# First latent attention: three-pass scores, reordered transforms, and every fourth turned tile copied by VectorE

**Profile.** How to read it: one execution, slowest core, us unless ns; L and a number is a source line. 1 busy time by engine, 2 the same in 40 slices (tenths; PEclk the granted TensorE clock), 3 DMA queues, 4 the chain that set the end, 5 groups by cost and what they waited for, 6 DMA issues and landing times.

```text
span 1048.5 us, 19857 instructions
## 1 busy us (share of the span) xinstructions
PE 1030.3 (98%) x7794; PEld 943.7 (90%) x7794; DVE 808.5 (77%) x1438; ACT 548.9 (52%) x949; POOL 118.2 (11%) x140
## 2 busy tenths in 40 slices
PE   7999999999999999999999999999999999999998
PEld 2887798999999899889999999878866899999998
DVE  2689777878888788776878887799449678888886
ACT  4646766444434485665443445445347765454543
POOL 2200031000000057410000000400152020000000
PEclk9999999999999999999999999999999999999999
DMA  9973366889898624536978775498451075656551
GB/s 365 409 275 130 132 223 225 302 322 354 321 356 323 240 90 160 215 121 205 337 261 278 250 257 175 125 338 302 158 114 32 33 250 165 227 197 210 168 196 41
DMA packets 68883, 232.84 MB, mean 222 GB/s; under 512 B 12304, under 2 KB 12720, under 8 KB 68432
## 3 DMA queue, kind: packets, MB, share of 16 engines
q1 hardware_dynamic: 62784, 227.20, 61.1%
q0 software_dynamic: 5888, 3.73, 1.7%
q10 hardware_dynamic: 144, 1.05, 0.3%
HBM read 230.85 MB, written 1.05 MB: 221 GB/s over the span
## 4 chain that ended last, share of the span: by engine, by line
PE 92%; DVE 5%; DMA 2%; ACT 1%; issue 0%; SPq 0%; DVEq 0%; ACTq 0%
PE bank L1950 25%; PE bank L1952 25%; PE bank L1951 25%; PE bank L2514 3%; PE bank L2118 3%; PE bank L2127 2%; PE bank L2141 2%; DMA a_raw<-ada 2%; DVE w_lo L1218 1%; PE bank L2036 1%; PE bank L2007 1%; DVE big L1320 1%; PE bank L1977 1%; PE bank L2397 1%; DVE a_raw L1272 1%; DVE h_lo L1328 1%
## 5 line engine op out<-in xcount | busy, mean ns | idle before, releaser
L1950 PE MATMUL bank<-h_hi,w_hi 128*128 128x256 f32 (+2 forms) x1408 | 404.0, 287 | 4.1 <-DVE h_lo L1328 3.5
L1952 PE MATMUL bank<-h_hi,w_lo 128*128 128x256 f32 (+2 forms) x1408 | 399.7, 284 | 0.0
L1951 PE MATMUL bank<-h_lo,w_hi 128*128 128x256 f32 (+2 forms) x1408 | 399.2, 284 | 0.0
L1218 DVE TENSOR_TENSOR w_lo<-w_raw,w_hi 128x1024 fp32r<-128x1024 f32 x271 | 327.5, 1231 | 61.4 <-ACT w_hi L717 61.2
L717 ACT CAST w_hi<-w_raw 128x1024 fp32r<-128x1024 f32 x271 | 275.3, 1045 | 52.8 <-PE bank L1952 50.9
L1950 PEld LDWEIGHTS bank<-h_hi,w_hi 128*128 128x128 f32 x1408 | 265.5, 189 | 10.8 <-issue 5.9
L1951 PEld LDWEIGHTS bank<-h_lo,w_hi 128*128 128x128 f32 x1408 | 266.0, 189 | 1.4 <-issue 0.2
L1952 PEld LDWEIGHTS bank<-h_hi,w_lo 128*128 128x128 f32 x1408 | 266.1, 189 | 1.1
L1950 PE MATMUL bank<-g_hi,w_hi 128*128 128x256 f32 x528 | 148.7, 282 | 0.1
L1952 PE MATMUL bank<-g_hi,w_lo 128*128 128x256 f32 x528 | 148.6, 281 | 0.0
L1951 PE MATMUL bank<-g_lo,w_hi 128*128 128x256 f32 x528 | 148.6, 281 | 0.0
(11 more groups left out here) (217 smaller groups left out, 1233.0 us busy)
## 6 DMA issues: line engine op xcount, KB each, us to landing
w_raw<-weights SPq DMA_DIRECT2D x281, 512.0 KB, 4.7
a_raw<-ada SPq DMA_DIRECT2D x140, 512.0 KB, 5.4
vals<-ada SPq DMA_DIRECT2D x4, 512.0 KB, 8.9
a_raw<-rpb POOLq DMA_DIRECT2D x9, 224.0 KB, 13.9
bias<-rpb POOLq DMA_DIRECT2D x7, 224.0 KB, 7.6
xT<-xt SPq DMA_DIRECT2D x1, 1024.0 KB, 8.4
big<-ctx SPq DMA_DIRECT2D x1, 1024.0 KB, 14.2
big<-ctx ACTq DMA_DIRECT2D x1, 1024.0 KB, 6.4
```

Of the source, the lines that this page charges most:

```text
L1218: nc.vector.tensor_tensor(w_lo[:, s, :], w_raw[:, s, :], w_hi[:, s, :].bitcast(fp), SUB)\
L1950: nc.tensor.matmul(out, a_hi, b_hi, start=start, stop=False)
L1951: nc.tensor.matmul(out, a_hi, b_lo, start=False, stop=False)
L1952: return nc.tensor.matmul(out, a_lo, b_hi, start=False, stop=stop)
```

**Starting point.**

- time, median of 3 runs: 1050.37 us (1049.84 to 1050.81)
- profiled execution, its own time: 1050.3 us
- span of the profile: 1048.5 us
- TensorE (PE) busy: 1030.3 us, 98%
- VectorE (DVE) busy: 808.5 us, 77%
- ScalarE (ACT) busy: 548.9 us, 52%
- GpSimd (POOL) busy: 118.2 us, 11%
- DMA: 222 GB/s mean
- chain of waits that ended last, by engine: PE 92%, DVE 5%, DMA 2%, ACT 1%

**Computes.**

```python
def latent_attention(q, k, v, k_ctx, v_ctx):
    ...
    scale = dq ** -0.5

    def block(qi):                                   # 128 queries
        s = jnp.einsum('bqhd,bhkd->bhqk', qi, kt).astype(jnp.float32) * scale
        p = jax.nn.softmax(s, axis=-1).astype(vt.dtype)
        return jnp.einsum('bhqk,bhkd->bqhd', p, vt)
...
def fourier_mix(u):
    ...
    y = jnp.fft.fft2(ug, axes=(1, 3), norm='ortho').real
...
o = jnp.concatenate([latent_attention(q, k, v, k_c, v_c), fourier_mix(u[..., EVEN_KV_END:])], axis=-1)
mix = o @ a_w_out[j]
...
x = x + g1 * mix
```

**Change tried.** The first attention's scores become three-pass products: ScalarE writes rounded high parts of queries and keys, VectorE the low parts, into parts of the arrays `h_hi`, `h_lo`, `g_hi`, `g_lo` and into weight slots 0 to 2 of the ring. The split of the fourth weight block of the output projection (slot 0) moves from the fifth turn of the loop over heads to the last. The first `dft2` gets bank 6 and comes ahead of the first scores, the second between the scores, and the exponentials, maxima, sums and low parts around them are put in a new order. Of the first attention's 16 turned tiles VectorE now copies four (every fourth), as the later attention's loop already did. The new arrays and semaphores and the places of the tiles:

```diff
--- before.py
+++ after.py
@@ -289,6 +289,10 @@
         q_lo = [g_lo[:, 0, :], g_lo[:, 1, :], h_lo[:, 6, T:2 * T]]
         rot2 = work[:, 2560:3072]
         vals0 = vals[:, :, 512:1024]
+        keys_hi = [(h_hi, h_lo)[h // 4][0:QK, 2 * (h % 4):2 * (h % 4) + 2, T:2 * T] for h in range(MLA_H)]
+        keys_lo = [(w_hi, w_lo)[h // 4][0:QK, 1 + h % 4 // 2, 512 * (h % 2):512 * (h % 2 + 1)] for h in range(MLA_H)]
+        quer_lo = [(w_lo, w_hi)[n][0:QK, 0, :].rearrange("p (h t) -> p h t", h=4) for n in range(2)]
+        quer_hi = [h_lo[0:QK, h, 0:T] for h in range(4)] + [g[0:QK, n, :] for g in (g_hi, g_lo) for n in range(2)]
 
         sgate = work[:, 0:512].rearrange("p (b t) -> p b t", b=2)
         confp = vals[:, 0:2, :].rearrange("p a b -> p (a b)")[:, 0:CG * 288].rearrange("p (g t) -> p g t", g=CG)
@@ -360,6 +364,7 @@
         k_summed, k_scaled, k_done, quer_ready = (
             sem("key_squares_whole"), sem("key_scales_ready"), sem("key_rows_done"), sem("queries_turned"))
         usq_ready, unit_ready, head_ready = sem("unit_sq"), sem("unit_gained"), sem("head_ready")
+        quer_hi_ready, quer_lo_ready, keys_lo_ready = sem("queries_hi"), sem("queries_lo"), sem("keys_lo")
         row_sq, rows_summed, row_scaled = sem("row_unit_sq"), sem("row_unit_summed"), sem("row_unit_scaled")
         nmax_ready, exp_ready, rinv_ready, pT_ready, pv_done, o_copied, o_normed = (
             sem("nmax_ready"), sem("exp_ready"), sem("row_sums_inverted"), sem("probT_ready"), sem("pv_done"),
@@ -440,18 +445,18 @@
             place_tile(("v0", t), (3, 0, 1, 7)[t], (v_ready, t + 1), None if t < 3 else used(W_UV))
         def place_keys(first):
             for n, b in enumerate((3, 2, 4, 5)):
-                place_tile(("ktr", first + n), b, (head_ready, first + n + 1))
+                place_tile(("ktr", first + n), b, (keys_lo_ready, first + n + 1))
 
         place_keys(0)
         for g in range(FN_T):
-            place_tile(("dft2", g), (3, 2, 4, 5)[g], (o_lo, g + 1))
+            place_tile(("dft2", g), (6, 3, 2, 4)[g], (o_lo, g + 1))
         place_keys(4)
 
         def turned_by(name, at0, n):
 
-            if name == "na" and n % 4 == 3:
-                return pT_other, n // 4 + 1
-            return pT_ready, at0 + n + 1 - ((n + 1) // 4 if name == "na" else 0)
+            if n % 4 == 3:
+                return pT_other, (at0 + n) // 4 + 1
+            return pT_ready, at0 + n + 1 - (at0 + n + 1) // 4
 
         def place_attention(name, heads, at0, o0):
             for n in range(2 * heads):
@@ -854,8 +859,10 @@
                             exponential(name, at0, query_scale, n)
                         if n >= 2:
                             turned(n - 2)
-                    if 1 <= j <= LEAD:
+                    if 1 <= j < LEAD:
                         split_to(w_next + j - 1)
+                    if j == (LEAD if name == "na" else heads - 1):
+                        split_to(w_next + LEAD - 1)
                     if j >= 4 and j % 2 == 0:
                         out_hi(j // 2 - 2)
                     if j >= 3 and j % 2:
@@ -1048,9 +1055,19 @@
             key_unit(2)
             key_root(1)
             key_unit(3)
+            def query_hi(half):
+
+                act.wait_ge(quer_ready, 4)
+                if half == 0:
+                    nc.scalar.copy(h_lo[0:QK, 0:4, 0:T], querT[0:QK, 0:4, :]).then_inc(quer_hi_ready, 1)
+                    return
+                for n, g in enumerate((g_hi, g_lo)):
+                    nc.scalar.copy(g[0:QK, :, :], querT[0:QK, 4 + 2 * n:6 + 2 * n, :]).then_inc(quer_hi_ready, 1)
+
             for n in range(4):
                 query_copy(n)
             key_root(2)
+            query_hi(0)
             key_root(3)
             warm(ACT.Exp)
             act.wait_ge(inv_ready, STAT_ORDER.index("kv") + 1)
@@ -1061,15 +1078,20 @@
             def key_copy(h):
 
                 b = wait_tile(act, ("ktr", h))
-                nc.scalar.activation(keysT[0:QK, h, :], b[0:QK, :], ACT.Copy, scale=pc("k_gain")[0:QK, :]).then_inc(head_ready, 1)
+                nc.scalar.activation(keys_hi[h], b[0:QK, :].rearrange("p (a t) -> p a t", a=2), ACT.Copy, scale=pc("k_gain")[0:QK, :]).then_inc(head_ready, 1)
 
             for h in range(4):
                 key_copy(h)
             mq0 = STATS["mq", 0][0]
             inverse_of = lambda n: stat[:, mq0 + row_of(n):mq0 + row_of(n) + 1]
-            for n in range(PROBS):
+            fourier_hi(0)
+            for n in range(2):
                 exponential("mla", 0, inverse_of, n)
-            for g in range(FN_T):
+            fourier_hi(1)
+            for n in range(2, PROBS):
+                exponential("mla", 0, inverse_of, n)
+            query_hi(1)
+            for g in range(2, FN_T):
                 fourier_hi(g)
             for h in range(4, MLA_H):
                 key_copy(h)
@@ -1408,7 +1430,7 @@
                 if name == "na":
                     biased_maxima(0)
                 for j in range(heads):
-                    if name == "na" and j >= 2 and j % 2 == 0:
+                    if j >= 2 and j % 2 == 0:
                         turned(2 * j - 1)
                     if name == "na" and j + 1 < heads:
                         biased_maxima(2 * j + 2)
@@ -1417,16 +1439,17 @@
                         maximum(name, 2 * j + 3)
                     if j % 2:
                         row_sums(j // 2)
-                    if 1 <= j <= LEAD:
+                    if 1 <= j < LEAD:
                         split_to(w_next + j - 1)
+                    if j == (LEAD if name == "na" else heads - 1):
+                        split_to(w_next + LEAD - 1)
                     if j >= 3 and j % 2:
                         out_normed(j // 2 - 1)
                     if name == "mla" and j >= 4 and j % 2 == 0:
                         out_lo(j // 2 - 2)
                     if name == "mla":
                         sum_mod_blocks(1)
-                if name == "na":
-                    turned(2 * heads - 1)
+                turned(2 * heads - 1)
                 if name == "mla":
                     out_lo(heads // 2 - 2)
                 out_normed(heads // 2 - 1)
@@ -1746,11 +1769,45 @@
                 if t < 3:
                     key_sums(t + 1)
                 key_scale(t)
-            sum_mod_blocks(4)
-            for n in range(4):
+            def query_low(half):
+
+                if half == 0:
+                    dve.wait_ge(quer_hi_ready, 1)
+                    nc.vector.tensor_tensor(quer_lo[0], querT[0:QK, 0:4, :], h_lo[0:QK, 0:4, 0:T].bitcast(fp), SUB)\
+                        .then_inc(quer_lo_ready, 1)
+                    return
+                for n, g in enumerate((g_hi, g_lo)):
+                    dve.wait_ge(quer_hi_ready, n + 2)
+                    heads = slice(4 + 2 * n, 6 + 2 * n)
+                    nc.vector.tensor_tensor(quer_lo[1][:, 2 * n:2 * n + 2, :], querT[0:QK, heads, :], g[0:QK, :, :].bitcast(fp), SUB)\
+                        .then_inc(quer_lo_ready, 1)
+
+            def key_low(h):
+
+                b = wait_tile(dve, ("ktr", h))
+                dve.wait_ge(head_ready, h + 1)
+                nc.vector.scalar_tensor_tensor(
+                    out=keys_lo[h].rearrange("p (a t) -> p a t", a=2), in0=b[0:QK, :].rearrange("p (a t) -> p a t", a=2),
+                    scalar=pc("k_gain")[0:QK, :], in1=keys_hi[h].bitcast(fp), op0=MUL, op1=SUB).then_inc(keys_lo_ready, 1)
+
+            query_low(0)
+            for h in range(4):
+                key_low(h)
+            fourier_lo(0)
+            sum_mod_blocks(1)
+            for n in range(2):
                 maximum("mla", n)
-            for g in range(FN_T):
-                fourier_lo(g)
+            sum_mod_blocks(1)
+            fourier_lo(1)
+            for n in range(2, 4):
+                maximum("mla", n)
+            query_low(1)
+            fourier_lo(2)
+            sum_mod_blocks(1)
+            fourier_lo(3)
+            for h in range(4, MLA_H):
+                key_low(h)
+            sum_mod_blocks(1)
             attention("mla", MLA_H, 0, 4, W_OUT0)
             add_mod_biases(sums_before(6))
             project_out(0, W_OUT0)
@@ -2115,8 +2172,11 @@
                     b = write_tile(pe, (name, "sc", n))
                     q, k = rows(2 * (j // 2) + n % 2)
                     t = j % 2
-                    nc.tensor.matmul(b[:, :], q[:, t * P:(t + 1) * P], k, start=True, stop=True)\
-                        .then_inc(full_of((name, "sc", n)), 1)
+                    if name == "mla":
+                        ins = split3(b[:, :], *(a[:, t * P:(t + 1) * P] for a in q), *k, True, True)
+                    else:
+                        ins = nc.tensor.matmul(b[:, :], q[:, t * P:(t + 1) * P], k, start=True, stop=True)
+                    ins.then_inc(full_of((name, "sc", n)), 1)
 
             def attention(name, heads, at0, rows, values, values_ready, begun):
 
@@ -2158,7 +2218,9 @@
```

(18 more changed lines are left out.)

**Predicted.** TensorE narrowly set the loop's pace, VectorE sharing the limit; TensorE's savings become waits. 3.1 us late at the last maximum and about 2 us of tail gave +5, shaded to +4: 1054.5 us, between 1049.0 and 1058.5.

**After the run.** New time over old: 1.0071, so slower.

The changed kernel takes 1057.74 us (median of 4 runs, 1057.17 to 1058.48) against 1050.23 us for the kernel before (1049.84 to 1050.81): the ratio is 1.0071, 95% interval 1.0054 to 1.0089, so it is slower by about 7.5 us. The profiled execution took 1057.18 us with a span of 1055.4 us; the span grew by 6.9 us.

What follows compares the result with a forecast made beforehand.

Steps and rivals of the forecast that it cites:

- TensorE's saving: Score tiles in the loop: six split matmuls cost 1.44 us against 1.82 per pair, eight pairs give back about 3.0 us.
- The first transform: On TensorE: the first transform fills a wait of 0.7 us.
- Ahead of the loop: VectorE before the loop: low parts of 4.9 and 2.4 us, gaps of 6.3 us; first loop maximum about 2.4 us later.
- In the loop: VectorE up to the last maximum: three turned copies add 1.8 us, the moved split removes 1.15; 3.1 us late.
- The tail: After the loop's last maximum: last turned tile behind split, output product and sums on VectorE, about 2 us more.
- The shading: Start of the output projection: the sum of +5 us was shaded to +4.
- the projection after it: Output projection after the attention: runs TensorE without gaps, so nothing there gives the late start back.
- The strongest other side: VectorE's waits vanish, TensorE stays the limit, 3.0 + 0.7 us arrive whole: 1046.7 us; faster by over 0.2% given 0.15.

**Why the direction was right and the size too small.**

**The main cause is VectorE's time in line.** The change gives VectorE some 10 us more to do (10.4 us of busy time), in the stage from 97 to 147 us, where it had only some 6 us of gaps ahead of the loop over heads and none in the loop until 137 us. With the 12 modulation sums of that stage cut short, the changed kernel takes 1050.27 us and the kernel before 1050.56: the loss of 7.5 us is gone, with all the rest of the change in place. The cut frees VectorE of about as much as the change put on it (11.4 us of busy time in that stretch of the kernel before), so it shows on which engine the loss arises, and not which part of the change makes it. The same cut in the kernel before is worth nothing, so VectorE was not what set the time there, but it had no room left either. Share of busy time did not show that: over 97 to 147 us TensorE was at 49.30 of 50 us and VectorE at 38.47. The Trainium skill (Perfetto Trace Analysis, Identifying the Most-Contended Engine) takes the engine with the highest share of busy time as the most contended one, and asks for other measures where TensorE's headroom is judged; with the change VectorE does have the highest share in this stretch (44.75 us against 41.27 for TensorE). Before it, the share gave no sign of how little room VectorE had; its missing idle time inside the loop, from 114 to 137 us, did.

**TensorE's saving: right in kind, a little too large, and of no use.** The prediction read 1.82 us for a pair of score tiles and 1.44 us for the split pair, 3.0 us for eight pairs. Measured: 1.58 us for the split pair, and 2.43 instead of 2.74 us together with the turning ahead of it, so about 2.5 us for eight. The first transform did fill the wait ahead of the first scores: TensorE goes from the last turned key at 98.63 us into it at 98.85. Both went into waits. In the kernel with the sums cut, where VectorE is free, the output projection starts at 139.48 us against 140.25, so of the 2.5 us less than a third reaches the end even there, behind a wait of 1.30 us for the last copy.

**Ahead of the loop: right in kind, too small.** The prediction set 7.3 us of added low parts against VectorE's 6.3 us of gaps, let 1.4 us of these stay as waits, and so had the first row maximum of the loop come 2.4 us late. It came 3.27 us late (117.34 against 114.07), with 2.10 us of waits: that is 0.7 of the missing 0.87 us, and the remainder is the work itself, 7.5 us and not 7.3. VectorE waits there for ScalarE's rounded high parts, and TensorE for banks that VectorE hands back late (1.40 and 0.83 us). With the low parts cut to single columns, 5.7 us less work, the maximum came only 1.67 us earlier, because VectorE's waits for ScalarE grew from 2.10 to 6.36 us. What else makes that maximum late was not taken apart run by run; two blocks of sums also stand right ahead of it now, and with the sums cut and all low parts in place it came at 113.61.

**In the loop: right.** Three copies of 0.60 us less the moved split of 1.15 us were to add 0.65 us up to the last maximum; 0.51 us were measured (3.78 less 3.27).

**The tail: right in kind, too small.** It was put at about 2 us, for the split, an output product and a block of sums ahead of the last turned copy, and was 2.91 us: the moved split also waits 1.24 us for ScalarE's high part, which the sum had no term for, and holds up the copy behind it. With that one copy moved ahead of the split the wait of 2.69 us ahead of the last weighing disappeared, the tail came down from 8.65 to 5.98 us (5.74 before the change), and the kernel took 1055.83 us. So both terms that came out too small, ahead of the loop and in the tail, lack waits of VectorE for ScalarE's high parts.

**The shading was wrong.** The sum stood at +5 us and was cut to +4 without a row that asked for it. The trace gives 3.27 + 0.51 + 2.91 = 6.69 us, and the projection after it gave nothing back, as was said. The times differ by 7.5 us; the profiled execution by 6.9 us. Where the rest of the median comes from stays open; the falls of the clock told of below are one candidate.

**The strongest other side fell.** It let VectorE's waits vanish in the new order and TensorE stay the limit, for 1046.7 us. Even with VectorE freed of the sums the kernel only came level with the one before.

**Which part weighs most.** Of the parts taken out by themselves, the four turned copies: with ScalarE doing them again the changed kernel took 1053.62 us (ratio 1.0025 against 1.0071), and put alone into the kernel before they cost 2.7 us (1053.49 against 1050.78). They weigh in twice, on VectorE's queue in the loop, where taking them out saved 1.78 us from the first to the last maximum, and through the last copy in the tail. Without them the changed kernel still takes 2.8 us more than the one before; three-pass scores and the new order were not tried alone. The gains and losses of the single parts overlap and don't add up.

**What to carry to other kernels.**

Look for the second engine that has no idle time in the stage, even at a low busy share over a longer stretch: what is put on that one is paid for (in this loop 0.51 us for 0.65 us of added work; ahead of it, where there were gaps, 3.27 us for 7.5), and what the first engine saves turns into waits. An instruction's place in the queue counts as much as its length: one 0.6 us copy behind a split and a sum held TensorE for 2.69 us. And don't shade a sum that rows carry towards zero without a row for it.

**What was not expected of the hardware.**

TensorE can lose its clock behind the new waits ahead of the loop; it did in two of three profiles with the same waits. In the profile of the kernel with the turned copies back on ScalarE (columns: PE, PEld, DVE, ACT, POOL busy, granted clock, DMA share, GB/s):

```profile
110.00:112.00 2.00, 0.64 (x4) 0.39 (x4) 2.00 (x5) 1.25 (x4) 0.00 (x0) 1.00 0.04 12
112.00:114.00 2.00, 1.55 (x8) 1.48 (x9) 1.72 (x5) 0.76 (x2) 0.00 (x0) 0.51 0.36 100
114.00:116.00 2.00, 2.00 (x12) 1.96 (x11) 1.53 (x3) 1.66 (x4) 0.00 (x0) 0.64 0.40 162
```

TensorE was busy for 0.64 of 2 us, and then the granted clock was 0.51, the lower of its two levels (1.2 of 2.4 GHz), and 0.64 as it returned to full. With the last copy moved ahead of the split the same two stretches showed 0.57 and 0.58. The first loop maximum came at 118.25, 0.91 us later than in the profile of the change; 0.27 us of that lag were there at the maximum before it (107.71 against 107.44), so 0.64 us arose in this stretch. In the profile with the last copy moved it is 0.64 us as well (0.83 less 0.19). In the profile of the change TensorE had the same 0.64 us of work from 110 to 112 and kept the full clock; there the clock had been low between 20 and 28 us (granted 0.70 and 0.87 in two stretches of 4 us), which cost nothing by 97 us: the turning of the keys starts at 97.06, against 97.07 before the change. The stretch from 110 us there:

```profile
110.00:112.00 2.00, 0.64 (x4) 0.39 (x4) 2.00 (x5) 1.25 (x3) 0.00 (x0) 1.00 0.03 8
112.00:114.00 2.00, 1.58 (x13) 1.33 (x14) 1.79 (x4) 1.21 (x3) 0.00 (x0) 1.00 0.52 178
```

The Trainium skill (TensorE: Matmul & The Clock Gate, What's actually happening) says that an idle TensorE is held at half its rate, and that the moment of the switch varies, since it isn't tied to the kernel's start. The traces fit the second: the same little work was followed by a fall in one profile and by none in the other.
